# Gated stages: the eight products with the high weight halves, then the eight with the low halves

**Trace summary.** The page is one execution under the profiler, slowest core; times in us unless marked ns, Lnnn a source line. Parts: engine busy times, 40 slices in busy tenths (PEclk is TensorE's granted clock), DMA queues, the critical chain, the costliest instruction groups (busy, mean ns, idle before and its releaser), DMA issues.

```text
span 1853.9 us, 31030 instructions
## 1 busy us (share of the span) xinstructions
PE 1810.8 (98%) x12378; PEld 1590.4 (86%) x12378; DVE 1361.8 (73%) x2255; ACT 1012.4 (55%) x1687; POOL 83.1 (4%) x161
## 2 busy tenths in 40 slices
PE   7999999999999999999999999999999999999998
PEld 6888888889888888888888888788888888988887
DVE  3758888866765158888888958588979897757664
ACT  3557654766665257654655411655556555466553
POOL 0000000000000000000101100010101010000000
PEclk9999999999999999999999999999999999999999
DMA  5256568433421256568788933588878887536552
GB/s 191 92 183 203 182 207 315 148 112 107 126 87 65 92 193 203 183 202 320 258 286 274 358 113 121 206 300 282 314 251 300 281 319 249 161 114 206 190 183 92
DMA packets 102382, 373.94 MB, mean 202 GB/s; under 512 B 11392, under 2 KB 11552, under 8 KB 101984
## 3 DMA queue, kind: packets, MB, share of 16 engines
q1 hardware_dynamic: 79920, 289.88, 45.6%
q0 software_dynamic: 22320, 82.09, 13.1%
HBM read 370.85 MB, written 1.08 MB: 201 GB/s over the span
## 4 chain that ended last, share of the span: by engine, by line
PE 91%; DVE 4%; ACT 3%; issue 1%; DMA 0%; DVEq 0%; SPq 0%; ACTq 0%
PE ps L505 40%; PE ps L506 20%; PE ps L510 4%; PE ps L511 4%; PE ps L512 4%; PE ps L1220 3%; PE ps L1943 3%; PE ps L857 2%; PE ps L1969 2%; PE ps L1042 1%; PE ps L1317 1%; PE ps L1328 1%; ACT weights_hi L473 1%; DVE weights_lo L480 1%; PE ps L317 1%
## 5 line engine op out<-in xcount | busy, mean ns | idle before, releaser
L505 PE MATMUL ps<-u_halves,weights_hi 128*128 128x512 f32 x2176 | 767.4, 398 | 2.1 <-DVE u_halves L379 1.3
L480 DVE TENSOR_TENSOR weights_lo<-weight_ring,weights_hi 128x1024 fp32r<-128x1024 f32 x477 | 583.1, 1223 | 156.3 <-ACT weights_hi L473 155.6
L473 ACT ACTIVATE weights_hi<-weight_ring 128x1024 fp32r<-128x1024 f32 x477 | 501.0, 1055 | 203.0 <-PE ps L506 188.3
L506 PE MATMUL ps<-u_halves,weights_lo 128*128 128x256 f32 x2176 | 609.8, 280 | 0.0
L505 PEld LDWEIGHTS ps<-u_halves,weights_hi 128*128 128x128 f32 x2176 | 408.7, 188 | 105.2 <-DVE u_halves L379 2.9
L506 PEld LDWEIGHTS ps<-u_halves,weights_lo 128*128 128x128 f32 x2176 | 410.6, 189 | 0.0
L505 PE MATMUL ps<-act_halves,weights_hi 128*128 128x512 f32 x952 | 335.6, 398 | 0.0
L506 PE MATMUL ps<-act_halves,weights_lo 128*128 128x256 f32 x952 | 266.8, 280 | 0.0
L505 PEld LDWEIGHTS ps<-act_halves,weights_hi 128*128 128x128 f32 x952 | 178.8, 188 | 44.2
L506 PEld LDWEIGHTS ps<-act_halves,weights_lo 128*128 128x128 f32 x952 | 179.7, 189 | 0.0
L680 DVE SCALAR_TENSOR_TENSOR ffn_tiles<-ffn_tiles,cond 128x1024 f32<-128x1024 f32 x144 | 175.4, 1220 | 4.1 <-DMA ffn_tiles<-in_ada 3.8
(11 more groups left out here) (284 smaller groups left out, 2226.4 us busy)
## 6 DMA issues: line engine op xcount, KB each, us to landing
weight_ring<-in_w SPq DMA_DIRECT2D x545, 512.0 KB, 4.0
ffn_tiles<-in_ada POOLq DMA_DIRECT2D x144, 512.0 KB, 5.5
scaled<-gates_scratch POOLq DMA_DIRECT2D x8, 512.0 KB, 5.9
arena<-in_alibi POOLq DMA_DIRECT2D x1, 1536.0 KB, 6.9
h<-in_x SPq DMA_DIRECT2D x4, 256.0 KB, 4.1
out<-u SPq DMA_DIRECT2D x1, 1024.0 KB, 3.9
consts<-in_consts SPq DMA_DIRECT2D x1, 704.0 KB, 9.4
cond<-in_cond SPq DMA_DIRECT2D x1, 512.0 KB, 10.6
```

The costliest lines, as they stand in the source:

```text
L473: nc.scalar.activation(w_slot(s)[0], ring[:, n % RING], ACT.Copy).then_inc(hi_ready, 1)
L480: nc.vector.tensor_tensor(lo, ring[:, n % RING], hi.bitcast(F32), ALU.subtract).then_inc(lo_ready, 1)
L505: nc.tensor.matmul(ps[:, bank], hi, halves, start=start, stop=False, skip_group_check=True)
L506: return nc.tensor.matmul(ps[:, bank, 0:T], lo, halves[:, 0], start=False, stop=stop, skip_group_check=True)
```

**Timings so far.**

| | before |
|---|---|
| device time, median of 3 | 1855.1 us (1855.02 to 1855.25) |
| the profiled execution, its own time | 1855.72 us |
| the profiled execution, span | 1853.9 us |
| granted TensorE clock, mean | 0.996 |
| TensorE (PE) busy | 1810.8 us, 98% |
| weight loads (PEld) busy | 1590.4 us, 86% |
| VectorE (DVE) busy | 1361.8 us, 73% |
| ScalarE (ACT) busy | 1012.4 us, 55% |
| chain that ended last, share of PE | 91% |
| of that, L505 and L506 | 40% and 20% |

**Computes.**

```python
def conv_glu_ffn(u, w_up, conv_w, conv_b, w_down):
    gu = u @ w_up
    gate = causal_dwconv(gu[..., :D_FF], conv_w) + conv_b
    return (jax.nn.silu(gate) * gu[..., D_FF:]) @ w_down

def swiglu(h, w_gate, w_up, w_down):
    return (jax.nn.silu(h @ w_gate) * (h @ w_up)) @ w_down
```

**Modification.** In every unit of the gated stages, beyond the first three of each up stage, the products with the high weight halves are all issued first and those with the low halves after them. In the down stage a run ends where the unit or the output tile ends. Which products are made, their operands, their PSUM banks and the semaphore signals are the same.

```diff
         def split_product(bank, hi, lo, halves, start, stop):
+            high_product(bank, hi, halves, start)
+            return low_product(bank, lo, halves, stop)
+
+        def high_product(bank, hi, halves, start):
             nc.tensor.matmul(ps[:, bank], hi, halves, start=start, stop=False, skip_group_check=True)
+
+        def low_product(bank, lo, halves, stop):
             return nc.tensor.matmul(ps[:, bank, 0:T], lo, halves[:, 0], start=False, stop=stop, skip_group_check=True)
...
                 s = split_wait(pe, q, j)
                 for c in range(C):
-                    last = split_product(up_bank(j), w_hi[:, s, c], w_lo[:, s, c], u_halves[:, c], c == 0, c == C - 1)
+                    high_product(up_bank(j), w_hi[:, s, c], u_halves[:, c], c == 0)
+                for c in range(C):
+                    last = low_product(up_bank(j), w_lo[:, s, c], u_halves[:, c], c == C - 1)
                 last.then_inc(unit_done, 1)
...
-                for f in range(nf):
+                f = 0
+                while f < nf:
                     x = c * nf + f
                     j = 2 * nf + x // C
                     if x % C == 0:
                         s = split_wait(pe, q, j)
-                    if c == 0:
-                        pe.wait_ge(act_lo_ready, F_BASE[q] + f + 1)
-                    w = w_hi[:, s, x % C], w_lo[:, s, x % C]
-                    if c == C - 1:
-                        last = split_product_whole(ps[:, c % 4, 0:T], *w, act_halves[:, f], f == 0, f == nf - 1)
-                    else:
-                        last = split_product(c % 4, *w, act_halves[:, f], f == 0, f == nf - 1)
-                    if x % C == C - 1:
+                    run = range(f, min(nf, f + C - x % C))
+                    for f in run:
+                        at = (c * nf + f) % C
+                        if c == 0:
+                            pe.wait_ge(act_lo_ready, F_BASE[q] + f + 1)
+                        if c == C - 1:
+                            nc.tensor.matmul(ps[:, c % 4, 0:T], w_hi[:, s, at], act_halves[:, f, 0], start=(f == 0), stop=False)
+                            nc.tensor.matmul(ps[:, c % 4, 0:T], w_hi[:, s, at], act_halves[:, f, 1], start=False, stop=False)
+                        else:
+                            high_product(c % 4, w_hi[:, s, at], act_halves[:, f], f == 0)
+                    for f in run:
+                        at = (c * nf + f) % C
+                        if c == C - 1:
+                            last = nc.tensor.matmul(ps[:, c % 4, 0:T], w_lo[:, s, at], act_halves[:, f, 0], start=False, stop=(f == nf - 1))
+                        else:
+                            last = low_product(c % 4, w_lo[:, s, at], act_halves[:, f], f == nf - 1)
+                    if at == C - 1:
                         last.then_inc(unit_done, 1)
                     elif f == nf - 1:
                         last.then_inc(down_done, 1)
+                    f += 1
```

**After the run.** The edit hardly moved the run time (-0.45%).

| | before | after |
|---|---|---|
| device time, median of 16 runs each | 1855.06 us (1847.17 to 1858.18) | 1845.98 us (1842.38 to 1849.87) |
| ratio | | 0.9955, 95% interval 0.9945 to 0.9966 |
| span of the profiled execution | 1853.9 us | 1845.0 us |
| TensorE (PE) busy / not busy | 1810.8 / 43.1 us | 1802.1 / 42.9 us |
| granted TensorE clock, mean | 0.996 | 0.996 |

The change makes the kernel 9.1 us faster. TensorE's idle time and its granted clock are the same in both profiles, so the time came out of its busy time: products follow each other faster. The costliest groups of the page after answer to the earlier trace rows (records, busy us, mean ns | idle before); line 509 is now the high product and line 512 the low one.

A forecast was written before the change was run, and what follows sets the result against it. TensorE was taken to bound the kernel wherever the change acts. Regrouping about 2984 pairs at 6 ns each would save 18 us at most, taken as 14 us, giving 1841 us, range 1812 to 1866.

The forecast's parts named there:

- The path: Gated stages: TensorE runs without a gap, waits should not grow, and only a product's time behind its own kind matters.
- The estimate of the steps: Products in a row: columns at 2.4 GHz plus 0.013 us each, so high 0.227 us, low 0.120 us, pair 0.347 us.
- The other reading: High products in a row: 0.216 us each, the repeat time of plain f32 products, for a gain near 50 us.
- the gain of a pair: Regrouped pairs of the gated stages: 6 ns less each over about 2984 pairs, 18 us at most, put down to width change.
- the cut to 14 us: Regrouped pairs: some fall in short runs, so 14 us was taken instead of the 18 us at most.
- The way to the other side: High products keep 0.235 us while low ones rise to 0.120 us: 2.5 ns more a pair, 1863 us; slower had 0.26.

**Why the prediction was right, and where it was off.**

**The path was right, but for a small wait.** The prediction said that TensorE has no gap in the gated stages, that no wait would grow, and that the result hangs only on how long a product takes behind one of its own kind. TensorE was not busy for 43.1 us before and for 42.9 us after, the granted clock was 0.996 in both, and 8.5 of the 9.0 us of span came from the six gated stages. One wait did grow: in the first down stage a high product waited 0.5 us for the split of the low weights, once.

**The main cause of the gain.** When 512-column and 256-column products alternate, both together usually take 353.3 ns, which is 6.6 ns more than the 226.7 + 120.0 = 346.7 ns that they take each among its own kind. In groups of eight they take 349.1 ns. That it takes mixed widths to pay this was shown by taking them away: with every low product widened to 512 columns the first gated stage took 250.15 us alternated and 250.16 us grouped, every step 226.7 ns in either order; and the last output columns, all of 256 columns, took 120 ns a product before and after. The rival is that the change of weight buffer costs the time, or the same activation tile twice in a row. The widened kernel in the alternated order keeps both and pays nothing for either, and the last output columns also change buffers at 120 ns a product. An alternated kernel whose low products take another tile, which removes the second of the two, took 0.9997 of the time before (0.9986 to 1.0008). Mixed widths do not always cost, though: the fifth of the six gated stages ran the alternated order at 346.7 ns a pair, nothing above the sum.

**The estimate of the steps was right at its limit.** It gave each product 13 ns of its own beside its columns and put a high product among high ones at 0.227 us. The widened kernels measured 226.7 ns, and so did the sixth to eighth high product of a group of eight. The other reading, 0.216 us as for an f32 product, which would have brought near 50 us, did not come about.

**The term that was mis-sized** is the gain of a pair, "6 ns less than now" times 2984, cut to 14 us; the kernel gained 9.1 us (1845.98 us, where 1841 us was forecast). It took every product of a group at its limit. Only the later high ones reach it. Mean steps in the groups of eight, in ns, from the starts in the trace after:

| place in the group | 1 | 2 | 3 | 4 | 5 | 6 | 7 | 8 | sum |
|---|---|---|---|---|---|---|---|---|---|
| high, 512 columns | 233.5 | 235.6 | 228.4 | 232.2 | 230.8 | 226.8 | 226.7 | 226.6 | 1840.6 |
| low, 256 columns | 113.4 | 119.1 | 120.1 | 119.8 | 120.2 | 120.0 | 119.9 | 119.9 | 952.4 |

Five high products pay 27 ns together, and the first two low ones give 7.5 ns back: near 19 ns a group, 2.4 ns a pair, which makes 349.1 ns of the 346.7 ns. And the 6 ns came from a mean over the kernel before (352.7 ns a pair) that hides two paces: five stages ran at 353.3 ns and save 4.2 ns a pair, while the fifth ran at 346.7 ns, at the limit already, and lost 1.4 us to the new order. Mean saving: near 3 ns a pair over 2984 pairs. That the forecast came within 5 us is in part luck: 6 ns a pair would have been 18 us, and the cut to 14 us was put down to the short runs of the down stages, which cost nothing. With 22 tiles a column, where runs of two, four and six products occur, a pair took 349.0 ns in the down stages; with 24 tiles, where all runs are of eight, 349.2 ns.

**The way to the other side** named in the prediction was that the high product keeps 235 ns while the low one rises to 120 ns. It was half there: on average the low product did rise, from 117 to 119 ns, but the high one fell from 236 to 230 ns.

**What stays open** is what makes the products behind a change of width slower. It is not one price for each change: groups of two take 348.3 ns a pair, groups of four 350.8 ns, groups of eight 349.1 ns and groups of sixteen 347.9 ns, and the whole kernel 0.9936, 0.9959, 0.9955 and 0.9925 of the time of the kernel before that ran beside it (in this order; the last with sixteen in the up stages only). Groups of sixteen came out clear of groups of eight and of four; the other intervals overlap, so the order among the rest comes from the traces. Nor was it found what puts a stage of the alternated order on its fast or its slow pace; the granted clock was 1.00 at both.

**What to carry to other kernels.**

Where TensorE runs without gaps, the order of equal work can still be worth a few parts in a thousand: read the distance of starts for each pair of kinds that follow each other, and expect the best pace only some products behind a change of width. The unequal widths were what to look at here, not the operands: products of one width cost the same in both orders that were run. Read the pace stage by stage before a saving is multiplied by a count, since one stage may already run at the limit, and measure a few group lengths, since a longer group is not always better than a shorter one: here groups of two took 348.3 ns a pair, groups of four and of eight 350.8 and 349.1 ns.

**What the runs showed of the hardware.**

- A split product with its own weight load among others of its width costs its columns at the granted 2.4 GHz plus about 13 ns, at both widths that were run: 120.0 ns for 256 columns (106.7 + 13.3) and 226.7 ns for 512 (213.3 + 13.4). The Trainium skill, TensorE: Matmul & The Clock Gate, section "Back-to-back issue gap", has about 216 ns for an isolated product of 512 columns and about 131 ns a product for a stream with weight loads at that width; the split products here took 226.7 ns and bear out neither, and the measurement decides.
- Plain f32 products of 256 columns repeat every 0.216 us in the trace before, against 0.120 us for split products of the same width.
- The same alternated stream has two stable paces, 353.3 and 346.7 ns a pair. The slow one repeats every three pairs (high 236, 232, 241; low 113, 118, 120), the fast one stays at high 230 to 233 and low 112 to 118. A stage was on its pace within its first ten products or so and kept it to the end. It was the fifth stage that ran fast in the trace before and the third in that of the alternated kernel whose low products take another tile. The granted clock was 1.00 at both paces. One stage on the other pace is 3.4 us, so some of the spread of the kernel before (1847.17 to 1858.18 us) may come from it; that was not shown.
